# Moving the pieces of the expert-bias split among the pieces of the input projection

**Trace summary.** One profiled execution on the slowest core, in us unless ns is written; L12 is line 12 of the kernel. 1 busy time (PEld: TensorE's weight loads), 2 busy tenths in 40 slices (PEclk: granted clock), 3 DMA queues, 4 the chain that ended last, 5 costly groups with the idle time before them and its releaser, 6 DMA issues.

```text
span 1264.5 us, 16471 instructions
## 1 busy us (share of the span) xinstructions
PE 1203.0 (95%) x6600; PEld 568.1 (45%) x6600; DVE 373.3 (30%) x919; ACT 201.3 (16%) x328; POOL 39.9 (3%) x62
## 2 busy tenths in 40 slices
PE   9999999999999999999999999998989899989996
PEld 8994477876443434334333323232333333333332
DVE  4656734634421221302202120302021221202133
ACT  4543321222210101011010101010100101010101
POOL 2201000000100000000000000000000000000001
PEclk9999999999999999999999999999999999999999
DMA  9994995989499999999999999999999999999993
GB/s 327 256 322 171 288 350 223 381 340 425 154 409 425 427 429 427 427 427 426 430 428 427 428 426 430 427 428 427 426 430 428 428 427 426 430 427 427 426 426 164
DMA packets 62644, 485.08 MB, mean 384 GB/s; under 512 B 6192, under 2 KB 6532, under 8 KB 34352
## 3 DMA queue, kind: packets, MB, share of 16 engines
q1 hardware_dynamic: 58576, 469.36, 91.2%
q0 software_dynamic: 3872, 15.12, 3.6%
q10 hardware_dynamic: 160, 0.10, 0.1%
HBM read 479.40 MB, written 5.17 MB: 383 GB/s over the span
## 4 chain that ended last, share of the span: by engine, by line
PE 67%; DMA 30%; DVE 2%; ACT 1%; issue 0%; SPq 0%; POOL 0%; DVEq 0%; POOLq 0%
PE ps L2125 28%; DMA late<-in_w_gate_up_dram 16%; DMA ring<-in_w_gate_up_dram 14%; PE ps L1685 11%; PE ps L2183 6%; PE ps L2165 6%; PE ps L1722 5%; PE ps L2097 1%; PE ps L1866 1%; PE ps L2191 1%; PE ps L1888 1%; PE ps L1665 1%; PE ps L2003 1%; PE ps L2026 1%; DVE arena L1287 1%; PE ps L2152 1%
## 5 line engine op out<-in xcount | busy, mean ns | idle before, releaser
L2125 PE MATMUL ps<-ring,arena 128*64 128x512 f32 x1536 | 360.2, 600 | 13.3 <-DMA ring<-in_w_gate_up_dram 13.3
L1582 DVE TENSOR_TENSOR arena<-arena,ps 128x264 f32<-128x264 f32 x128 | 55.2, 431 | 574.2 <-PE ps L2183 574.2
L2125 PEld LDWEIGHTS ps<-ring,arena 128*64 128x64 f32 x1536 | 98.9, 136 | 198.6 <-issue 160.9
L2165 PE MATMUL ps<-ring,arena 128*64 128x512 f32 x768 | 171.6, 596 | 13.4 <-DMA ring<-in_w_down_dram 13.4
L2165 PEld LDWEIGHTS ps<-ring,arena 128*64 128x64 f32 x768 | 53.8, 137 | 118.0 <-issue 104.2
L1004 ACT ACTIVATE arena<-arena 128x512 f32<-128x512 f32 x32 | 20.2, 632 | 470.8 <-DVE arena L1565 470.8
L2183 PE MATMUL ps<-arena 128*128 128x264 f32 x256 | 91.3, 438 | 0.0
L2125 PE MATMUL ps<-late,arena 128*64 128x512 f32 x384 | 90.0, 596 | 0.0
L1685 PE MATMUL ps<-arena,ring 128*128 128x256 f32 x384 | 88.1, 380 | 0.0
L2183 PEld LDWEIGHTS ps<-arena 128*128 128x128 f32 x256 | 38.1, 188 | 103.8 <-issue 103.8
L1685 PEld LDWEIGHTS ps<-arena,ring 128*128 128x128 f32 x384 | 70.9, 189 | 10.8 <-issue 1.8
(11 more groups left out here) (297 smaller groups left out, 955.9 us busy)
## 6 DMA issues: line engine op xcount, KB each, us to landing
ring<-in_w_gate_up_dram SPq DMA_DIRECT2D x96, 2048.0 KB, 33.8
ring<-in_w_down_dram SPq DMA_DIRECT2D x48, 2048.0 KB, 34.4
late<-in_w_gate_up_dram SPq DMA_DIRECT2D x16, 2048.0 KB, 33.8
arena<-in_w_gate_up_dram SPq DMA_DIRECT2D x16, 1024.0 KB, 31.9
late<-in_w_gate_up_dram SPq DMA_DIRECT2D x16, 1024.0 KB, 34.2
late<-in_w_down_dram SPq DMA_DIRECT2D x8, 2048.0 KB, 35.3
ring<-in_w_in_dram SPq DMA_DIRECT2D x11, 1024.0 KB, 19.5
ring<-in_cache_mem_k_dram SPq DMA_DIRECT2D x8, 1024.0 KB, 7.0
```

Source lines behind the costliest of these rows:

```text
L1582: nc.vector.tensor_tensor(xT[:, c, :], xT[:, c, :], ps[:, 2 + c % 2, 0:T], ALU.add).then_inc(e_y_out, 1)
L2125: ins = mm(ps[64 * j:64 * j + 64, 6 * a + gu, :], x, w[:, D * gu + 512 * j:D * gu + 512 * j + 512], start=(c < 0), stop=(c == 7), skip_gro ...
L2165: ins = mm(ps[64 * j:64 * j + 64, 4 + half, :], x, w[:, kk, 512 * half:512 * half + 512], start=(m == 0), stop=(m == 7), skip_group_check= ...
```

**Starting point.**

| what | value |
|---|---|
| time, median of 3 runs | 1266.34 us (1266.12 to 1268.13) |
| profiled execution | 1266.34 us, span 1264.5 us |
| PE, DVE, ACT, POOL busy | 95%, 30%, 16%, 3% |
| granted TensorE clock | 0.998 |
| chain that ended last | PE 67%, DMA 30%, DVE 2%, ACT 1% |
| DMA | mean 384 GB/s over the span |

**Task.**

```python
proj = x @ w_in                                   # 1024 x 3072: conv gates, q, k, v
mem_k, mem_v = mem_prompt @ w_mem_k, mem_prompt @ w_mem_v
...
gu = xblk @ w_gate_up[e] + b_gate_up[e]           # 32 experts, bias of 2048 each
g, u = jnp.split(gu, 2, axis=-1)
```

**Change tried.** The six copies on ScalarE move from behind the high parts of pieces 6, 7, 9, 10, 12 and 14 to behind those of 3, 5, 7, 9, 11 and 13. VectorE's four subtractions move to earlier places among its low parts. Nothing is added or removed.

```diff
-BIAS_PARTS = (6, 7, 9, 10, 12, 14)
+BIAS_PARTS = (3, 5, 7, 9, 11, 13)
...
-            low_parts(4, 7)
+            low_parts(4, 5)
+            bias_rest(2 * NX, 0, 1)
+            low_parts(5, 7)
             bias_turned()
             low_parts(7, 8)
-            bias_rest(2 * NX, 0, 1)
+            bias_rest(2 * NX, 1, 2)
             low_parts(8, 9)
+            bias_rest(NX, 0, 3)
             for c in range(DC):
                 dve.wait_ge(s_mT, c + 1)
                 nc.vector.tensor_copy(memT[:, c, :], ps[:, 4 + c % 4, 0:MT]).then_inc(s_mT_out, 1)
                 if c == 3:
                     low_parts(9, 10)
-            bias_rest(2 * NX, 1, 2)
             low_parts(10, 11)
-            bias_rest(NX, 0, 3)
+            bias_rest(NX, 1, 4)
             low_parts(11, 12)
-            bias_rest(NX, 1, 4)
```

**Effect.** The kernel now needs 0.68% more time.

The changed kernel takes 1274.97 us (median; 1274.35 to 1276.47) against 1266.23 us for the kernel before in the same comparison: 8.7 us more, ratio 1.0068 with a 95% interval of 1.0051 to 1.0086. The forecast was 1271.6 us with a range up to 1274.0 us. The direction was right; the size was not, and the time lies above the range.

The account below looks back on a forecast made before the run. The prediction took TensorE to set the time where the change acts; 1266.3 us before, plus 4.9 us for piece 4's later start and 0.4 us more, gave 1271.6 us, between 1270.0 and 1274.0 us.

Parts of the forecast that it names:

- That the copy would wait for its DMA, and that TensorE would starve: First bias copy, behind piece 3's rounding ending at 19.7 us, waits some 6 us for bias landing at about 25.9 us.
- When piece 4 starts again: In the input projection, TensorE starts piece 4 at 29.3 us in place of 24.4 us, a loss of 4.9 us.
- The path behind the landing: Between bias landing and piece 4: bias piece about 1.0, rounding 1.05, rest 1.23, handovers about 0.1; 3.4 us in all.
- The failed step: At piece 4 of the input projection, the stall was priced at 4.9 us of later start, with no term for the clock.
- The subtraction of VectorE ahead of the copies of the turned memory: One bias rest of about 1.2 us now precedes those copies, which had 0.74 us of slack; costs some 0.3 us more.
- a gap of about 0.1 us: A gap near 52 us that may close, giving back about 0.1 us.
- The forecast's sum: For the whole kernel, 1266.3 + 4.9 + 0.4 = 1271.6 us.
- That nothing gives the loss back: DMA idles from 320 to 330 us waiting for TensorE, so a full ring takes nothing back; the loss reaches the end.

**Why the prediction was right in its direction and too small in its size.**

**The main cause.** The change puts the first bias copy behind ScalarE's rounding of weight piece 3 in place of piece 6. ScalarE works in order, and the bias lands only at 26.25 us, so ScalarE waits 7.52 us and the rounding of piece 4 waits behind the copy. TensorE has nothing for 6.1 us and then runs two pieces at a fallen clock, in 8.70 us in place of 5.95 us. With this one copy moved and all else as before, the kernel took 1275.26 us, as long as the changed kernel (1274.97 us); with the first copy behind piece 5, the second behind piece 6 and the other moves kept, it took 1266.72 us against 1266.23 us before, no difference that can be measured.

**That the copy would wait for its DMA, and that TensorE would starve: right.** The prediction read from the trace before that the bias DMAs are issued from 15.83 us and land 7.6 to 10.1 us later, while the new place of the copy comes at 19.7 us. In the changed kernel the landing times were 7.7 to 9.9 us. With the bias DMAs issued ahead of the small parameter loads, some 3 us earlier, the stall shrank from 6.1 to 2.0 us and the kernel took 1271.56 us, so it is the landing that sets the stall (1.1 us of those 4.1 us are a later start of TensorE in that execution). By the Trainium skill ("DMA: Bandwidth & Descriptors", section "Anatomy of one DMA — SWDGE (gpsimd) path"), a GpSimd DMA takes about 2.0 us plus its bytes over 436 GB/s. For 256 KB an estimate from that page is 2.6 us, by which the last one, issued at 16.4 us, would have landed at about 19.0 us, 0.2 us after ScalarE came to the copy. The trace has 7.7 to 9.9 us, three to four times as much for each, while the DMA engines had a busy share of about 1.0; the measurement decides.

**When piece 4 starts again: 4.9 us later forecast, 5.2 us measured.** The forecast was a start at 29.3 us in place of 24.4 us; it came at 29.64 us. The path behind the landing was right: bias copy, rounding, rest and handovers took 29.64 - 26.27 = 3.37 us where 3.4 us was summed, and the copy started at 26.27 us and not at 25.9 us. The idle time of TensorE is longer, 6.1 us, because its projection had started 0.96 us earlier in that execution and so ran out of work earlier. An event that is tied to a DMA does not shift with the engines: an earlier start lengthens the wait and is lost.

**The failed step: a term was missing, the clock.** The prediction priced the stall as the wait alone and let TensorE go on at full speed behind it, without a reason. In the trace the granted clock fell from 1.00 to 0.50 (2.4 to 1.2 GHz) during the stall and stayed there until about 35.4 us, and pieces 4 and 5 took 8.70 us in place of 5.95 us: +2.7 us. With TensorE kept busy on products of no use for 5.3 us of the stall, piece 4 still waiting for the bias, the clock stayed at 1.00 and the kernel took 1272.37 us in place of 1274.97 us, so some 2.6 us of the loss are the clock's. With this term the forecast of 1271.6 us would have been 1274.3 us. In the stretch of the change the trace before holds only gaps of under 1 us, at a clock of 1.00, and nothing of 5 us. But its end shows what a long one does: TensorE's last product ends at 1255.4 us, and the clock is at 0.50 from 1260 us on:

```profile
1255.00:1260.00 5.00, 0.43 (x1) 0.00 (x0) 4.85 (x10) 0.41 (x2) 4.85 (x2) 0.99 0.19 79
1260.00:1265.00 5.00, 0.00 (x0) 0.00 (x0) 2.29 (x3) 0.00 (x0) 0.00 (x1) 0.50 0.36 137
```

(Length, busy time and count of the five engines, granted clock, DMA share, GB/s.) By the Trainium skill ("TensorE: Matmul & The Clock Gate", section "What's actually happening") "the default state is throttled, and activity releases the throttle"; the trace agrees for the stall, with 0.50 behind it and 1.00 again once the pieces had run for some 6 us, though both traces stand at 1.00 in their first 2 us, with TensorE busy for 0.08 us.

**The subtraction of VectorE ahead of the copies of the turned memory: right, and cancelled.** Forecast +0.3 us, measured +0.3 us from the start of piece 6 to that of piece 8 (8.54 against 8.24 us); later the projection got 0.3 us back where a gap of about 0.1 us had been forecast to close. Net nothing, as the 1266.72 us with these moves and the first two copies later show. The forecast's sum also slipped here: it added 0.4 us where its own terms give 0.3, or 0.2 with the gap closed.

**That nothing gives the loss back: right.** DMA stood idle ahead of the experts in both kernels (share 0.00 from 320 to 330 us before, from 330 to 340 us after), and the first products of the experts moved from 331.14 to 340.17 us, 9.0 us later. The spans of these two executions differ by 9.6 us and the medians by 8.7 us.

**What stays open.** Of the 9.0 us between the two traces, 5.2 us are the later start of piece 4 and 2.7 us the clock. The last 1.0 us is a term that the forecast didn't have: near 185 us TensorE waited 0.9 us for a cached value tile, and these products took 6.3 us in place of 5.3 us. One trace was taken of each kernel, and they don't settle whether that is the change's. The products took 6.3 to 7.4 us in all four kernels with a stall of TensorE of 1.7 us or more; 6.6 us in the one without a stall that cost nothing (1266.72 us); and 5.3 us in the kernel before and in the one whose stall was filled for 10.3 us.

**What to carry to other kernels.**

Before work is moved up on an engine that works in order, look up when its data land, not only how long it takes: a copy of 1.04 us cost 8.7 us here because it stood in front of something that TensorE needed. Two pieces later the same copy waited 1.6 us and cost nothing, as ScalarE had nothing to do then until TensorE freed a buffer; so what counts is whether the engine would have stood still anyway, and how far its next consumer is. And price a stall of TensorE twice, once for the wait and once for the products behind it that run at the lower clock (5.2 us and 2.7 us here). If a stall of some microseconds can't be avoided, idle products (their result is never read) that end inside it save the second part (1274.97 to 1272.37 us), while idle products that outlast it delay what stands behind them (10.3 us of them ended 4.4 us after the weights were ready: 1276.48 us).

**What the runs showed of the hardware.**

- The clock fell behind a gap of TensorE as short as 2.0 us: with the bias loaded earlier TensorE was idle from 24.7 to 26.7 us, ran at 1.00 for some 1.5 us, and only then the clock fell to 0.50, until about 31.7 us. So the fall may come after the gap is over, while the engine is busy, and is easily missed when one looks only at the gap. A gap of 1.7 us, left where 5.3 us of idle products filled the rest of the stall, brought no fall.
- In the stall of 6.1 us the fall came inside the gap, some 5 us after TensorE's last product; in a stall of 5.9 us, with the first copy alone moved, under 3 us after it. The two pieces behind took 8.70 and 7.72 us, so the price of two stalls of nearly one length differed by 1 us.
- A product of float32 operands with 512 columns stands in the trace as two matmuls of 0.43 us each, so 12 of them are 10.3 us.
- Three DMAs of 256 KB from GpSimd's queue took 7.6 to 10.5 us each to land, in every kernel, while the weights were prefetched and the DMA engines had a busy share of about 1.0.
